# First norm's root multiplied in behind the input projection, with x loaded and split in pieces

### What is the reference?

```python
def rms_norm(x, g):
    xf = x.astype(jnp.float32)
    y = xf * lax.rsqrt(jnp.mean(xf * xf, axis=-1, keepdims=True) + EPS)
    return (y * g.astype(jnp.float32)).astype(x.dtype)
...
    proj = rms_norm(x, norm_g) @ w_in
    g_qkv, g_z, g_a, g_b, s_z, s_xbc, s_dt = jnp.split(
        proj, np.cumsum(IN_A_WIDTHS)[:-1].tolist(), axis=-1)
    qkv, gdn_conv = causal_conv(g_qkv, gconv0, conv_gdn_w)
...
    beta = jax.nn.sigmoid(g_b.astype(f32))
    g = -jnp.exp(gdn_A_log.astype(f32)) * jax.nn.softplus(g_a.astype(f32) + gdn_dt_bias)
...
    xbc, ssm_conv = causal_conv(s_xbc, sconv0, conv_ssm_w)
```

### What does the change do?

The root of the first norm is no longer multiplied into x ahead of the projection: x times gain is split, and the root (now held in `sqsum`) is multiplied into each output tile by VectorE as it leaves PSUM, where ScalarE copied it before. The gain goes into the gate weights, and the root of each token reaches the gates through five small matmuls that turn it from a row to a column. The norm's sum on TensorE moves behind the projection's first output tile. x is loaded in four pieces, with the first weight tile after the first piece; the gains are loaded first, and the other constants after half of x. The page table moves to the pool's queue. Some semaphores are merged.

```diff
+            for k in range(4):
+                sp_.dma_start(xres[:, 2 * k:2 * k + 2], A['x'][:, 2 * k:2 * k + 2]).then_inc(x_loaded[k], 16)
+                if k == 0:
+                    load('proj', 0, 0)
...
+            pool.dma_start(gains[:], A['gains']).then_inc(s('gains_loaded'), 16)
+            pool.wait_ge(x_loaded[1], 16)
             pool.dma_start(cst[:, :, :], A['consts']).then_inc(c_loaded, 16)
...
-                    up(0, norm, (lambda: norm_sum(norm)) if norm in (1, 3) else None)
+                    up(0, norm, (lambda: norm_sum(norm)) if norm in (0, 1, 3) else None)
...
-            pe.wait_ge(c_loaded, 16)
-            norm_sum(0)
-
             split_gemm('proj', xnh, xnl, 0, 1, norm=0)
 
-            pe.wait_ge(g_loaded, 16 * len(SMALLS))
+            pe.wait_ge(s('gprep_ready'), 1)
+            pe.wait_ge(s('rinv_ready'), 1)
             for t in range(5):
                 for k in range(KD):
                     toks = slice(t * 128, min((t + 1) * 128, TOK))
-                    ins = mm(PS[0:toks.stop - toks.start, 6, t * NGATE:(t + 1) * NGATE], xraw[:, k, toks], wgate[:, k, :],
-                             k == 0, k == KD - 1)
+                    mm(PS[0:toks.stop - toks.start, 6, t * NGATE:(t + 1) * NGATE], xres[:, k, toks], wgate[:, k, :],
+                       k == 0, k == KD - 1)
+                ins = mm(PS[0:toks.stop - toks.start, 6, 5 * NGATE + t:5 * NGATE + t + 1], sqsum[:, toks], ident[:, 0:1])
             ins.then_inc(s('gates_mm'), 1)
...
+            act.wait_ge(s('gains_loaded'), 16)
             for k in range(KD):
-                square(0, k, (x_loaded, 48))
-            for u in range(2):
-                high('proj', 0, u)
+                act.wait_ge(x_loaded[k // 2], 16)
+                act.activation(xnh[:, k, :], xres[:, k, :], ACT.Copy, scale=gains[:, 0, k:k + 1]).then_inc(s('xn_hi'), 1)
+                if k:
+                    square(0, k - 1, (x_loaded[(k - 1) // 2], 16))
+                if k == 1:
+                    high('proj', 0, 0)
+            square(0, KD - 1, (x_loaded[3], 16))
+            high('proj', 0, 1)
             act.wait_ge(g_loaded, 16 * len(SMALLS))
             norm_root(0)
...
-                    act.activation(two(raw[:, p, 3:3 + TOK]), bank2(2 * p), ACT.Copy).then_inc(s('raw_ready'), 1)
...
+            for k in range(KD):
+                gained_low(0, k)
+                if k == 1:
+                    low('proj', 0, 0)
+                if k:
+                    square_added(k - 1)
+            low('proj', 0, 1)
+            dve.wait_ge(c_loaded, 16)
+            dve.wait_ge(g_loaded, 16 * len(SMALLS))
+            st(tt(wgate[:, :, :], wgate[:, :, :], over(gains[:, 0, :], NGATE), ALU.mult), s('gprep_ready'))
             dve.wait_ge(s('rinv_ready'), 1)
-            for k in range(KD + 1):
-                if k < KD:
-                    st(stt(out=xraw[:, k, :], in0=xres[:, k, :], scalar=gains[:, 0, k:k + 1], in1=rinv[:, 0, :],
-                           op0=ALU.mult, op1=ALU.mult), s('xn_raw'))
-                if k:
-                    dve.wait_ge(s('xn_hi'), k)
-                    st(tt(xnl[:, k - 1, :], xraw[:, k - 1, :], xnh[:, k - 1, :].bitcast(F32), ALU.subtract), s('xn_ready'))
 
             def conv_turn(i, first):
                 for u in range(4):
...
+                    dve.wait_ge(gemm_ready[p], i * 2 + (u // 2 + 1))
+                    tt(two(raw[:, p, 3:3 + TOK]), bank2(2 * p), two(sqsum[:, :]), ALU.mult).then_inc(tile_taken[p], 1)
                     low('proj', i if u < 2 else i + 1, (u + 2) % 4)
-                    dve.wait_ge(s('raw_ready'), j + 1)
+                    dve.wait_ge(tile_taken[p], i * 2 + (u // 2 + 1))
```

More of the change, by code:

```diff
@@ L69 @@
 C_GDN, C_D, C_SSM, C_QA, C_KVA, C_QN, C_QR, C_KR, C_KN, C_EPS, C_QK, NSMALL = 0, 1, 5, 9, 13, 15, 16, 17, 18, 19, 20, 21
-SMALLS = ['w_gate', 'gains', 'convw', 'convb', 'small', 'gatec', 'prev']
+SMALLS = ['w_gate', 'convw', 'convb', 'small', 'gatec', 'prev', 'page_table']
 class Steps:
@@ L128, in split @@
             return nc.alloc_sbuf_tensor_at(name, [128, tiles, TOK], F32R, offset=base + 4 * first * TOK)
-        xraw = hid[:, 20:28]
         xnh, xnl = split("xnh", 0, KD), split("xnl", KD, KD)
@@ L272, in build @@
         spt = sqsum[:, 0:256]
+        roott = sb("roott", 128, 5)
         rqs, qr, krn = sb("rqs", 128, 4, MH), sb("qr", 128, ROUNDS, 32), sb("krn", 128, ROUNDS)
@@ L283, in unit @@
             return units[n % 3]
-        x_loaded, c_loaded, g_loaded = sem("x_loaded"), sem("c_loaded"), sem("g_loaded")
+        c_loaded, g_loaded = sem("c_loaded"), sem("g_loaded")
+        x_loaded = [sem(f"x_loaded{k}") for k in range(4)]
         w_loaded = [sem(f"w_loaded{u}") for u in range(4)]
@@ L300, in build @@
             xdt_ready btm_ready ce_ready yt_mm yt_taken hup_mm h_ready rec_stored st_loaded
-            sprep_ready spread_mm spread_ready rhs2_ready sv_mm vnt_ready qks_mm row_mm row_ready
-            sel_mm sel_taken y0_mm xds_ready hsel_mm hsel_taken s_decayed osq_ready osq_mm
+            sprep_ready spread_mm spread_ready rhs2_ready sv_mm vnt_ready row_mm row_ready
+            sel_mm sel_taken y0_mm xds_ready hsel_mm hsel_taken s_decayed
             mix_ready dve_own h0_loaded ln_ready rinv_ready big_stored out_stored
-            w_hi w_split part_done xn_raw xn_hi hid_hi hid_ready mix_split silu_ready up_ready
+            w_hi w_split part_done gains_loaded xn_hi hid_hi hid_ready mix_split silu_ready up_ready
             kr_mm rot_ready cq_sq cq_mm c_norm c_hi c_split kn_sq kn_mm
@@ L350, in _ @@
         def _(sp_):
-            for k in range(2):
-                sp_.dma_start(xres[:, 4 * k:4 * k + 4], A['x'][:, 4 * k:4 * k + 4]).then_inc(x_loaded, 16)
-            sp_.dma_start(ptab[:, :], A['page_table']).then_inc(x_loaded, 16)
             def load(stage, i, u):
@@ L362, in load @@
                 sp_.dma_start(wring[u][:, 0:n], src).then_inc(w_loaded[u], 16)
+            for k in range(4):
+                sp_.dma_start(xres[:, 2 * k:2 * k + 2], A['x'][:, 2 * k:2 * k + 2]).then_inc(x_loaded[k], 16)
+                if k == 0:
+                    load('proj', 0, 0)
             def pages():
-                sp_.wait_ge(x_loaded, 48)
+                sp_.wait_ge(g_loaded, 16 * len(SMALLS))
                 for n in (0, 1):
@@ L386, in _ @@
                         sp_.wait_ge(*slot_freed(before, TURNS[before] - 1, u))
-                    load(stage, 0, u)
+                    if before or u:
+                        load(stage, 0, u)
                 if stage in ('inc', 'uq', 'dn0', 'dn1'):
@@ L409, in _ @@
         def _(pool):
+            pool.dma_start(gains[:], A['gains']).then_inc(s('gains_loaded'), 16)
+            pool.wait_ge(x_loaded[1], 16)
             pool.dma_start(cst[:, :, :], A['consts']).then_inc(c_loaded, 16)
-            for dst, src in zip((wgate, gains, convw, convb, small, gatec, prev), SMALLS):
+            for dst, src in zip((wgate, convw, convb, small, gatec, prev, ptab), SMALLS):
                 pool.dma_start(dst[:], A[src]).then_inc(g_loaded, 16)
@@ L478, in _ @@
             pool.dma_start(O['rows_r'], invr).then_inc(s('out_stored'), 16)
-            pool.wait_ge(x_loaded, 48)
             for n in (0, 1):
@@ L556, in norm_sum @@
             def norm_sum(n):
+                if n == 0:
+                    pe.wait_ge(c_loaded, 16)
                 pe.wait_ge(s('sq_added'), (KD - 1) * (n + 1))
@@ L742, in _ @@
             pe.wait_ge(s('ot_taken'), NCH)
-            mm(PS[:, 2, 0:GH * NS], const('ones'), qkp.rearrange("p a b -> p (a b)")).then_inc(s('qks_mm'), 1)
+            mm(PS[:, 2, 0:GH * NS], const('ones'), qkp.rearrange("p a b -> p (a b)")).then_inc(s('spread_mm'), 1)
             pe.wait_ge(s('sprep_ready'), 3)
-            mm(PS[:, 5, 0:SG * NS], const('ones'), bcp.rearrange("p a b -> p (a b)")).then_inc(s('qks_mm'), 1)
+            mm(PS[:, 5, 0:SG * NS], const('ones'), bcp.rearrange("p a b -> p (a b)")).then_inc(s('spread_mm'), 1)
             pe.wait_ge(s('st_loaded'), 16)
@@ L772, in _ @@
                 e = j if j < 4 else 4 + (j - 4) // 2
-                pe.wait_ge(s('osq_ready'), j + 1)
+                pe.wait_ge(s('l2sq_ready'), 8 + j + 1)
                 if e >= 2 and (j < 4 or j % 2 == 0):
@@ L776, in _ @@
                 both(4 + 2 * (e % 2), const('ones_128' if j < 4 else 'ones_256'), sq[:, j % 2, :],
-                     j < 4 or j % 2 == 0, j < 4 or j % 2 == 1).then_inc(s('osq_mm'), 1)
+                     j < 4 or j % 2 == 0, j < 4 or j % 2 == 1).then_inc(s('l2_mm'), 1)
             def spread_rows(k):
@@ L1103, in norm_root @@
                 act.wait_ge(s('ssq_mm'), n + 1)
-                rsqrt(R_NORM[n], two(rinv[:, R_NORM[n] % 2, :]), bank2(4))
+                rsqrt(R_NORM[n], two(rinv[:, R_NORM[n] % 2, :] if n else sqsum[:, :]), bank2(4))
             def high(stage, i, u):
@@ L1189, in take_tile @@
                     high('proj', i if u < 2 else i + 1, (u + 2) % 4)
```

(68 more changed lines are left out.)

### Where does the old version spend its time?

How to read it: one execution, slowest core, us unless ns; L and a number is a source line. 1 busy time by engine, 2 the same in 40 slices (tenths; PEclk the granted TensorE clock), 3 DMA queues, 4 the chain that set the end, 5 groups by cost and what they waited for, 6 DMA issues and landing times.

```text
span 1641.4 us, 29432 instructions
## 1 busy us (share of the span) xinstructions
PE 1548.5 (94%) x11992; PEld 1451.3 (88%) x11992; DVE 746.3 (45%) x1235; ACT 602.5 (37%) x932; POOL 154.9 (9%) x188
## 2 busy tenths in 40 slices
PE   4999978887799999999999999899999999999999
PEld 4999977776677999999999986677789999999999
DVE  5577355654376444444323344455524444444222
ACT  4455532221242444343222253456624434442111
POOL 1000022220411000000001000153111000000000
PEclk9899989898599999999999999999979999999999
DMA  5223200002024223322323232155422233322332
GB/s 184 65 81 99 78 1 1 1 1 111 6 71 156 89 90 89 97 95 86 101 89 96 68 92 78 59 171 158 134 78 86 90 94 97 90 89 84 97 92 75
DMA packets 46275, 140.28 MB, mean 85 GB/s; under 512 B 6706, under 2 KB 16018, under 8 KB 45042
## 3 DMA queue, kind: packets, MB, share of 16 engines
q1 hardware_dynamic: 39842, 114.38, 22.7%
q0 software_dynamic: 6064, 20.60, 4.0%
q10 hardware_dynamic: 288, 4.19, 0.7%
HBM read 130.34 MB, written 7.76 MB: 84 GB/s over the span
## 4 chain that ended last, share of the span: by engine, by line
PE 89%; DVE 5%; ACT 3%; issue 1%; DMA 1%; POOL 0%; SPq 0%; DVEq 0%; ACTq 0%
PE PS L502 87%; PE PS L956 1%; DVE arena L1680 1%; DMA ptab<-in_page_table 1%; DMA arena<-in_s_gdn 1%; DVE arena L1707 0%; POOL arena L434 0%; DVE arena L1598 0%; ACT rinv L1098 0%; DVE xnl L1602 0%; DVE sqsum L1502 0%; ACT arena L1433 0%; ACT rinv L1100 0%; ACT arena L1245 0%; DVE arena L1741 0%
## 5 line engine op out<-in xcount | busy, mean ns | idle before, releaser
L502 PE MATMUL PS<-xnh,wsplit 128*128 128x260 f32 x3904 | 637.4, 285 | 6.7 <-DVE xnl L1602 4.1
L502 PEld LDWEIGHTS PS<-xnh,wsplit 128*128 128x128 f32 x3904 | 541.3, 190 | 8.5 <-issue 7.4
L502 PE MATMUL PS<-xnl,wsplit 128*128 128x260 f32 x1952 | 394.8, 284 | 0.0
L1111 ACT ACTIVATE wsplit<-wring 128x1024 fp32r<-128x1024 f32 x176 | 182.8, 1041 | 464.5 <-PE PS L502 457.9
L1544 DVE TENSOR_TENSOR wsplit<-wring,wsplit 128x1024 fp32r<-128x1024 f32 x176 | 210.9, 1200 | 246.6 <-ACT wsplit L1111 246.5
L502 PEld LDWEIGHTS PS<-xnl,wsplit 128*128 128x128 f32 x1952 | 302.5, 190 | 0.0
L502 PE MATMUL PS<-arena 128*128 128x128 f32 (+8 forms) x1424 | 229.8, 316 | 29.5 <-DVE arena L1680 5.6
L502 PEld LDWEIGHTS PS<-arena 128*128 128x128 f32 (+1 forms) x1424 | 199.7, 219 | 60.1 <-issue 21.6
L502 PE MATMUL PS<-hidh,wsplit 128*128 128x260 f32 x1408 | 226.6, 283 | 0.0
L502 PEld LDWEIGHTS PS<-hidh,wsplit 128*128 128x128 f32 x1408 | 192.9, 188 | 0.0
L502 PE MATMUL PS<-hidl,wsplit 128*128 128x260 f32 x704 | 141.3, 282 | 0.0
(11 more groups left out here) (349 smaller groups left out, 1641.9 us busy)
## 6 DMA issues: line engine op xcount, KB each, us to landing
wring<-in_w_gu SPq DMA_DIRECT2D x88, 512.0 KB, 3.5
wring<-in_w_dn SPq DMA_DIRECT2D x32, 512.0 KB, 3.5
wring<-in_w_proj SPq DMA_DIRECT2D x28, 512.0 KB, 3.6
wring<-in_w_dn SPq DMA_DIRECT2D x16, 384.0 KB, 3.1
wring<-in_w_outa SPq DMA_DIRECT2D x8, 512.0 KB, 3.6
wring<-in_w_inc SPq DMA_DIRECT2D x8, 512.0 KB, 3.6
wring<-in_w_uq SPq DMA_DIRECT2D x8, 512.0 KB, 4.7
wring<-in_w_outc SPq DMA_DIRECT2D x8, 512.0 KB, 3.9
```

The lines of the kernel that those rows point to most:

```text
L502: return pe.matmul(out, lhsT, rhs, start=start, stop=stop)
L1111: act.activation(dst[:, 0:w], wring[u][:, 0:w], ACT.Copy).then_inc(s('w_hi'), 1)
```

### How fast was the old version?

| What | Value |
|---|---|
| time, median of 3 runs | 1647.71 us (1645.3 to 1648.59) |
| the profiled execution's own time | 1643.05 us |
| its span | 1641.4 us |
| PE (TensorE matmul) busy | 1548.5 us, 94% |
| DVE (VectorE) busy | 746.3 us, 45% |
| ACT (ScalarE) busy | 602.5 us, 37% |
| the chain that ended last | PE 89%, DVE 5%, ACT 3% |

### Faster or slower?

The changed kernel takes 1632.18 us (median of 4 runs, 1631.14 to 1634.24); the kernel before, timed beside it, takes 1646.51 us (1644.95 to 1648.59).

A forecast was written before the change was run, and what follows sets the result against it. The prediction took TensorE to bound this stretch once the projection runs, behind a serial start. 11.5 us gained, less 1.4 for gate matmuls and 1 for half clock, made about 9 us: 1638.7 us, range 1633.5 to 1643.5.

The forecast's parts named there:

- That the root leaves the path, and that splitting starts with the first quarter of x: Serial start ahead of the projection: splitting no longer waits for the root and can begin at 5 us.
- The last tile of x split at 18 to 19 us, the first output tile done at 19.5: Projection's start: eight tiles at about 1.6 us each of VectorE and one weight split of 1.23 us give these times.
- The norm's sum at 3.5 us behind the first tile: TensorE after the first output tile: the sum takes 3.5 us, or ends later if the constants come after 20 us.
- the 23.3 us forecast: TensorE goes on with the projection's second output tile at about 23.3 us, 11.5 us sooner than 34.8.
- 1 us kept for a half clock during the sum or the second tile: TensorE early in the projection: a half clock there costs 1 to 3 us, taken as 1.
- 1.4 us for five more gate matmuls: Gates: 40 matmuls at half clock take some 11 us, so five more add about 1.4 us.
- VectorE's work for a tile at 5.1 us, under TensorE's 5.7, so that the stage stays with TensorE and nothing is given back: Projection stage: VectorE's work for a tile rises from 4.4 to 5.1 us, and TensorE's 5.7 still sets the pace.
- The slower outcome that was named: Projection: multiply and waits make VectorE's tile 6.2 us over 28 tiles, costing 14 us; kernel takes 1653 us; slower 0.04.
- the forecast of 11.5 - 1.4 - 1: Whole kernel: earlier second tile, less the added gate matmuls and the half clock, gives about 9 us.
- the stated range: Whole kernel's time after the change: 1633.5 to 1643.5 us.

### Why the prediction came out too small

The kernel became 14.3 us faster because the projection's second output tile begins at 20.03 us instead of about 34.8. Three steps of the change make these 14.7 us. Taking the root off the path lets x be split without the norm, and putting the norm's sum behind the first output tile lets TensorE begin without it: with these two, but x, weights and constants loaded as before, the second tile began at 26.66 us, 8.1 us sooner, and the kernel took 1640.64 us against 1645.65. Loading x in pieces lets the splits begin at 6.08 us instead of 12.51: these are the other 6.6 us. With the root moved and the new loads, but the sum ahead of the first tile, the second tile began at 29.0 us and the kernel took 1641.6 us. With the new loads alone, and the root still ahead of the projection, the kernel took 1643.66 us, which is not told apart from 1645.65: the squares were added up at 12.05 us, but the norm's sum then waited for the constants until 16.43. What an early x is worth there with the constants in time is not shown.

- **That the root leaves the path, and that splitting starts with the first quarter of x:** right, and so was the direction. TensorE bounds the projection up to 56.6 us and from 133.06 on; between them VectorE does, as the point on its work says.
- **The last tile of x split at 18 to 19 us, the first output tile done at 19.5:** the last split ended at 17.58 us and the tile was done at about 18.4, 1.1 us sooner. The start was later than put (6.08 instead of 5 us, as the gains landed only then), but a tile of x took about 1.3 us instead of 1.6: from 10.41 on, VectorE's splits follow each other every 1.28 us.
- **The norm's sum at 3.5 us behind the first tile:** this is the term that failed most. The 3.5 us were read from a trace in which TensorE had stood idle until the sum, and its matmuls took 641 ns each. Behind the first tile they took 382 ns and the sum 1.56 us. With the sum put back ahead of the first tile they took 641 ns again. With the 1.1 us of the tile before it, this makes 3.0 of the 3.3 us by which the second tile began sooner than the 23.3 us forecast; the rest is in the forecast's own sum, as 19.5 and 3.5 make 23.0.
- **1 us kept for a half clock during the sum or the second tile:** no run shows this cost. TensorE worked at half rate from 10.21 to about 15.5 us, without a gap, but that cost next to nothing: the last tile of x was split at 17.58 us and its matmuls take 0.7, so that at full rate the first output tile would have been done at about 18.3 instead of 18.4 (an estimate from these rows). The Trainium skill, "TensorE: Matmul & The Clock Gate", section "Part 1: The HAM clock gate (the "warmup" mystery)", says that the throttled state is the default and that activity releases it; the traces agree, with 641 ns on an idle engine and 382 ns on one at work for 8 us.
- **1.4 us for five more gate matmuls:** a true cost that did not show. The gates took 11.2 us (37.4 to 48.57) against 11.4 before (51.7 to 63.06), since the clock fell 5.5 us into them instead of 3.5. In another trace with the same 45 matmuls it fell after 2.5 us, and they took 14.0 us.
- **VectorE's work for a tile at 5.1 us, under TensorE's 5.7, so that the stage stays with TensorE and nothing is given back:** this step failed. The 4.4 us to which the multiply was added were the busy stretch of one tile; from tile to tile VectorE took 4.74 us at its fastest before the change and 5.36 after it. And from the first tile of each turn of four to the second it takes 8.14 us, before the change and after it, as VectorE there waits for a weight split of ScalarE, which ends the turn before and loads a table (1.28 us) first. Four tiles thus take VectorE 24.22 us, 6.05 each, where TensorE set the pace before with 23.07, 5.77 each; with ScalarE's copy put back and the multiply left out they took 23.05. So the chain of waits runs through VectorE and ScalarE from 56.6 to 133.06 us, and TensorE waits for split weights, 0.36 us at 108.84 and 0.89 at 133.06. Less half of the time at half clock, the stretch from the gates to the last tile takes 148.0 to 148.1 us in three kernels with the multiply and 146.2 to 146.4 in three without: 1.7 us. The slower outcome that was named, with 6.2 us for a tile, thus had the mechanism right and the tile nearly so. It cost 1.7 us and not 14, as TensorE's first wait comes only at 108.84 and the last eight tiles have no convolution.
- **The clock behind the gates:** not in the forecast. It stayed at half for 4.6 us there instead of 2.4, which costs 1.1 us.

The sum by the traces: 14.7 us sooner at the second tile, 14.5 at the end of the gates, less 1.7 for the multiply and 1.1 for a longer time at half clock, leaves 11.7 at the projection's last tile and 11.4 at the end of the span. Against the forecast of 11.5 - 1.4 - 1, three terms were too cautious, by 3.2, 1.2 and 1 us, and two costs were left out, 1.7 and 1.1 us; they cancel in part. The medians differ by 14.3. A gain of 11.4 us would lie inside the stated range, so that the time fell below it rests on the other 2.9 us. The interval of the ratio, 11.4 to 17.0 us, holds both; the 25 runs of the kernel before lie between 1641.87 and 1648.63 us, and its profiled execution, 1643.05, near the low end. One longer execution has a trace, that of the kernel with the loads as before (1642.69 us, its shortest took 1637.10): it lost 2.2 us to the clock in the gates, and behind the projection it took 1433.8 us where the other traces take 1430.0 to 1431.1. So the clock makes executions differ in more than one place, and by the right size. The kernel before was not traced in one of its longer executions, so what makes the 2.9 us stays open.

### What carries over to other kernels?

A scale that is constant along the contraction can go behind the matmul, and it pays most at the start of a kernel, where nothing else can hide a norm; it pays in full only if the loads are cut so that the first piece can be worked on alone. The small sum on TensorE that the norm needs is best put behind real work, not ahead of it: there it cost 1.6 us, and ahead 3.2 and a slow first tile. Price an instruction from a row in which its engine stood as it will stand after the change. Before work is moved to an engine with time to spare, take that engine's time over a whole turn with its waits: here one tile fitted (5.36 us under 5.77), and four with the wait between turns did not (24.22 over 23.07).

### What did the runs show of the hardware that was not expected?

- The granted clock does not show a cold start. It reads 1.00 from 18 to 21 us in the kernel before, while the sum's matmuls take 641 ns instead of 382; the durations of one form have to be compared.
- TensorE's clock fell to 0.50 during the gate matmuls (128x16, float32) in all six traces although the engine shows no gap there. It fell 2.5 to 5.7 us after the first gate weights, and it came back 2.2 to 5.6 us after the last. The same 45 matmuls took 11.1 to 14.0 us by that alone.
- A transfer of 16 KB, the gains, took 4.64 us from issue to landing, and it set the start of the splits: the first quarter of x, 520 KB, had been worked on at 4.83 us in the kernel with the loads alone, 1.25 us sooner than the first split at 6.08.
- Constants that are asked for early slow x down. With 1,280 KB of constants asked for at 2.08 us x was in at 12.51 us, although the first weight tile stood behind it; with the new loads alone, the constants behind half of x and the first weight tile ahead of most of it, nothing waited for x from 8.92 us on and its last square ran at 11.34 us. The Trainium skill, "Trainium Kernel Development and Optimization", section "Key Constraints", says that transfers issued from several engines' queues run on the same DMA engines and interleave; the traces agree with it.
